# Attention loop of a hybrid encoder layer: another order of turns, copies, root and w_out rows

**Trace summary.** How to read it: one execution, slowest core, us unless ns; L and a number is a source line. 1 busy time by engine, 2 the same in 40 slices (tenths; PEclk the granted TensorE clock), 3 DMA queues, 4 the chain that set the end, 5 groups by cost and what they waited for, 6 DMA issues and landing times. The chain is left out here.

```text
span 1020.9 us, 11985 instructions; the slowest of 8 cores (1013.7 to 1020.9 us)
## 1 busy us (share of the span) xinstructions
PE 975.8 (96%) x4461; PEld 797.2 (78%) x4461; DVE 704.9 (69%) x901; ACT 439.7 (43%) x652; POOL 374.9 (37%) x203
## 2 busy tenths in 40 slices
PE   5999999999999999999999999999999999897886
PEld 5888888888888888877788888887777887566664
DVE  5895886767766766666778767742887657567675
ACT  6751543243243243243333334641337224485562
POOL 0227666645645645315454134100100140034453
PEclk9999999999999999999999999999999999999998
DMA  8204243422423422399973335003335685289970
GB/s 246 84 1 134 83 155 93 134 83 93 136 81 93 145 72 93 104 309 304 313 187 96 93 93 154 1 1 103 88 83 167 109 202 186 92 235 298 298 259 21
DMA packets 99931, 141.03 MB, mean 138 GB/s; under 512 B 20801, under 2 KB 69122, under 8 KB 98466
## 3 DMA queue, kind: packets, MB, share of 16 engines
q1 hardware_dynamic: 90658, 122.80, 40.6%
q10 hardware_dynamic: 9024, 17.30, 5.6%
q0 software_dynamic: 192, 0.16, 0.1%
HBM read 119.44 MB, written 20.81 MB: 137 GB/s over the span
## 5 line engine op out<-in xcount | busy, mean ns | idle before, releaser
L93 PE MATMUL bank<-b_hi,a_w_hi 128*128 128x512 f32 x560 | 217.9, 389 | 0.0
L94 PE MATMUL bank<-b_lo,a_w_hi 128*128 128x512 f32 x560 | 217.9, 389 | 0.0
L95 PE MATMUL bank<-b_hi,a_w_lo 128*128 128x512 f32 x560 | 217.9, 389 | 0.0
L93 PE MATMUL bank<-down_hi,act_hi 128*128 128x512 f32 x308 | 120.2, 390 | 2.9 <-DVE down_lo L828 2.5
L95 PEld LDWEIGHTS bank<-b_hi,a_w_lo 128*128 128x128 f32 x560 | 105.1, 188 | 21.9
L94 PEld LDWEIGHTS bank<-b_lo,a_w_hi 128*128 128x128 f32 x560 | 105.1, 188 | 21.8
L93 PEld LDWEIGHTS bank<-b_hi,a_w_hi 128*128 128x128 f32 x560 | 105.1, 188 | 21.7
L95 PE MATMUL bank<-down_hi,act_lo 128*128 128x512 f32 x308 | 120.0, 389 | 0.0
L94 PE MATMUL bank<-down_lo,act_hi 128*128 128x512 f32 x308 | 119.9, 389 | 0.0
L803 POOL TENSOR_TENSOR down_sum<-down,down 128x1024 f32<-128x1024 f32 (+1 forms) x30 | 74.4, 2483 | 106.6 <-DVE down_lo L828 96.2
L351 POOL TENSOR_TENSOR a_w_sum<-raw_up 128x512 f32<-128x512 f32 x50 | 72.6, 1465 | 106.5 <-PE bank L95 47.2
(11 more groups left out here) (295 smaller groups left out, 1844.2 us busy)
## 6 DMA issues: line engine op xcount, KB each, us to landing
raw_act<-act_scratch ACTq DMA_DIRECT2D x30, 512.0 KB, 6.4
act_scratch<-act_sums SPq DMA_DIRECT2D x11, 1280.0 KB, 4.5
proj_raw<-w_in SPq DMA_DIRECT2D x48, 256.0 KB, 5.9
raw_up<-w_up SPq DMA_DIRECT2D x11, 1024.0 KB, 7.6
f_down<-w_down SPq DMA_DIRECT2D x11, 1024.0 KB, 14.9
f_raw<-w_gate SPq DMA_DIRECT2D x11, 1024.0 KB, 13.4
f_raw<-w_up SPq DMA_DIRECT2D x11, 1024.0 KB, 16.4
raw_gate<-w_gate SPq DMA_DIRECT2D x10, 1024.0 KB, 6.8
```

Source lines behind the costliest of these rows:

```text
L93: pe.matmul(out, w_hi, r_hi, start=first, stop=False)
L94: pe.matmul(out, w_hi, r_lo, start=False, stop=False)
L95: return pe.matmul(out, w_lo, r_hi, start=False, stop=last)
```

**Timings so far.**

| what | value |
|---|---|
| time, median of 3 runs | 1022.59 us (1022.13 to 1022.78) |
| the profiled execution | 1022.72 us, slowest core's span 1020.9 us |
| TensorE busy | 96% of the span |
| loop on TensorE, from the last state sums to the last w_out product | 854.75 to 898.5 us |
| TensorE's other waits from 850 to 930 us: on a maximum, on y_ml | 0.7 us, 0.4 us |
| ScalarE's table loads for the head norm's root, between two exponentials | 2 x 1.28 us |
| splitting a quarter of chunk 0: ScalarE high part, VectorE low part | 1.06 us, 1.23 us |
| chain that ended last, from 850 us: share of the loads of w_down | 35.8% |
| chain: SyncE's issues after the last w_out product | 898.54 to 909.72 us, then such a load to 924.13 us |
| granted TensorE clock, 855 to 920 us | 1.00 |

**Task.**

```python
def reference(x, ...):
    x = x + 0.5 * swiglu(rmsnorm(x, norm_ffn1), w1_gate, w1_up, w1_down)
    h = rmsnorm(x, norm_mix)
    c_ml, v_ml, o_ml, g_ml, q_na, k_na, v_na = jnp.split(h @ w_in, SPLITS, axis=-1)
    y_ml = mlstm_mixer(c_ml, v_ml, o_ml, g_ml + b_gates, ...)   # 4 heads x 128, both directions
    y_na = na_mixer(q_na, k_na, v_na, gq_na, gk_na, rpb)        # 8 heads x 64, 8x16 window
    x = x + jnp.concatenate([y_ml, y_na], axis=-1) @ w_out
    x = x + 0.5 * swiglu(rmsnorm(x, norm_ffn2), w2_gate, w2_up, w2_down)
    return rmsnorm(x, norm_final)

# end of mlstm_mixer
    hs = h_fwd + h_bwd
    hn = rmsnorm(hs, gn)                     # over the 128 of a head
    return sigmoid(o) * hn
# heart of na_mixer
    p = softmax(q_r @ k_win + bias)
    return p @ v_win
```

**Modification.** The first turn comes ahead of the state sums on TensorE, and `absorb(1)` follows step 0's turn on VectorE. The values of each pair of heads get a bank (or part) of their own and are copied when the pair is done, where two pairs shared one copy. The Sqrt of the head norm comes after the last exponential, and y_ml, its transposes and its copy later. The products of w_out's rows go one row at a time: pairs 0 and 1 in steps 5 and 6, y_ml's rows after the last values, the third pair's row in `finish` before the wait on the last copy, the last pair's row after it. Chunk 0's splitting moves to the end of the loop.

```diff
@@ -1592,7 +1592,9 @@
     local = lambda h: banks[6 + h // 2][:, (h % 2) * (MLD + 1):(h % 2 + 1) * (MLD + 1)]
     score_bank = banks[5]
     main_bank, rest, left = lambda n: banks[2 + n % MAIN], banks[4][:, 0:P], banks[5][:, 0:P]
-    turn_main, out_bank, y_bank = lambda n: banks[n % 2], banks[6], banks[7]
+    turn_main = lambda n: banks[0 if n < 3 else n % 2]
+    out_bank = lambda pair: banks[(6, 7, 6, 4)[pair]]
+    y_bank = banks[3]
 
 
     SUM_BANKS = (6, 7, 1)
@@ -1720,33 +1722,33 @@
             act.activation(probs_t[:, n % 2, 0:4], turn_main(n)[:].rearrange("p (b q) -> p b q", q=P), ACT.Copy)\
                .then_inc(n_t_scalar, 1)
 
-        def read_values(group):
-            act.wait_ge(n_out, 4 * group + 4)
+        def read_values(pair):
+            act.wait_ge(n_out, ROWS * (pair + 1))
             for h in range(2):
-                rows = out_bank[heads[h], :].rearrange("d (a r q) -> d a r q", a=2, r=ROWS)
-                act.activation(y_na[heads[h], 2 * group:2 * group + 2].rearrange("d a (r q) -> d a r q", r=ROWS),
-                               rows[:, :, :, heads[h]][:, :, :, ::-1], ACT.Copy).then_inc(n_read, 1)
+                rows = out_bank(pair)[heads[h], 0:ROWS * P].rearrange("d (r q) -> d r q", r=ROWS)
+                act.activation(y_na[heads[h], pair].rearrange("d (r q) -> d r q", r=ROWS),
+                               rows[:, :, heads[h]][:, :, ::-1], ACT.Copy).then_inc(n_read, 1)
 
         exponentials(act, 2)
         read_turned(0)
-        act.wait_ge(h_added, 2)
-        act.activation(h_squares[:], hs[:], ACT.Square).then_inc(squared, 1)
-        for n in range(STEPS):
-            if n == 4:
-                read_values(0)
+        for n in range(STEPS - 1):
             if n and n + 2 < STEPS:
                 exponentials(act, n + 2)
-            if n + 1 < STEPS:
-                read_turned(n + 1)
+            read_turned(n + 1)
             if n == 1:
+                act.wait_ge(h_added, 2)
+                act.activation(h_squares[:], hs[:], ACT.Square).then_inc(squared, 1)
+            if n == STEPS - 3:
                 act.wait_ge(mean_ready, 1)
                 act.activation(h_root[:], h_meansq[:], ACT.Sqrt).then_inc(root_ready, 1)
-            if n == 4:
-                act.wait_ge(y_turned, 1)
-                act.activation(y_ml_t[:].rearrange("p h t -> p (h t)"), y_bank[:], ACT.Copy).then_inc(y_read, 1)
-            if n >= 4:
-                prefetch.high(act, 0, [n - 4])
-        read_values(1)
+            if n in (2, 4, 6):
+                read_values(n // 2 - 1)
+        prefetch.high(act, 0, [0])
+        act.wait_ge(y_turned, 1)
+        act.activation(y_ml_t[:].rearrange("p h t -> p (h t)"), y_bank[:], ACT.Copy).then_inc(y_read, 1)
+        prefetch.high(act, 0, [1, 2])
+        read_values(PAIRS - 1)
+        prefetch.high(act, 0, [3])
 
     def take_state(dve, j):
 
@@ -1876,22 +1878,23 @@
 
         maxima(dve, 2)
         normalise(dve, 1)
+        read_turned(0)
+        normalise(dve, 2)
         absorb(0)
-        absorb(1)
-        read_turned(0)
-        for n in range(STEPS):
-            if n + 2 < STEPS:
+        for n in range(STEPS - 1):
+            if n and n + 2 < STEPS:
                 normalise(dve, n + 2)
             if n + AHEAD < STEPS:
                 maxima(dve, n + AHEAD)
-            if n + 1 < STEPS:
-                read_turned(n + 1)
+            read_turned(n + 1)
             if n == 0:
+                absorb(1)
+            if n == 2:
                 dve.wait_ge(squared, 1)
                 dve.tensor_reduce(h_sumsq[:], h_squares[:], AX.X, ALU.add).then_inc(summed, 1)
                 dve.wait_ge(summed, 1)
                 dve.tensor_scalar(h_meansq[:], h_sumsq[:], 1.0 / MLD, EPS, ALU.mult, ALU.add).then_inc(mean_ready, 1)
-            if n == 2:
+            if n == STEPS - 3:
                 dve.wait_ge(root_ready, 1)
                 dve.reciprocal(h_rstd[:], h_root[:]).then_inc(rstd_ready, 1)
                 dve.wait_ge(rstd_ready, 1)
@@ -1899,8 +1902,7 @@
                 for h in range(MLH):
                     dve.scalar_tensor_tensor(out=y_ml[:, h], in0=hs[:, h], scalar=h_rstd[:, h:h + 1], in1=sh.o[:, h],
                                              op0=ALU.mult, op1=ALU.mult).then_inc(y_ready, 1)
-            if n >= 4:
-                prefetch.low(dve, 0, [n - 4])
+        prefetch.low(dve, 0, range(4))
 
     def own_queries_and_keys(pe):
         pe.wait_ge(sh.w_qk_loaded, 32)
@@ -2016,12 +2018,12 @@
             own_scores(pe)
             scores(pe, 1)
 
-    def mix_rows(pe, half, rows, first, last_row):
-        for k in rows:
-            source = y_ml_t[:, k] if k < MLH else y_na[:, k - MLH]
-            last = pe.matmul(mix_bank[half][:], source, prefetch.mix[:, k, half * BANK:(half + 1) * BANK],
-                             start=(k == first), stop=(k == last_row))
-        return last
+    MIX_ORDER = (MLH, MLH + 1, *range(MLH), MLH + 2, MLH + 3)
+
+    def mix_row(pe, half, k):
+        source = y_ml_t[:, k] if k < MLH else y_na[:, k - MLH]
+        return pe.matmul(mix_bank[half][:], source, prefetch.mix[:, k, half * BANK:(half + 1) * BANK],
+                         start=(k == MIX_ORDER[0]), stop=(k == MIX_ORDER[-1]))
 
     def tensor(pe):
         def sums(d):
@@ -2039,11 +2041,11 @@
             pe.wait_ge(n_scaled, n + 1)
             if n == 0:
                 sh.wait_read(pe, sh.first_v + NC - 2)
-            if n == 1:
+                pe.wait_ge(weighted_ready, DIRS)
+            if n == 3:
                 pe.wait_ge(h_added, DIRS)
-            if n >= 2:
-                pe.wait_ge(n_t_scalar, n - 1)
             if n:
+                pe.wait_ge(n_t_scalar, n if n < 3 else n - 1)
                 pe.wait_ge(n_t_vector, n)
             for b in range(WINB):
                 out = turn_main(n)[:, b * P:(b + 1) * P] if b < 4 else left
@@ -2056,47 +2058,51 @@
             pe.wait_ge(n_t_vector, n + 1)
             if n == 0:
                 pe.wait_ge(h_added, 1)
+            if n == 2:
+                pe.wait_ge(h_added, DIRS)
             if n == 4:
                 pe.wait_ge(n_read, 2)
             for b in range(WINB):
-                last = pe.matmul(out_bank[:, (n % 4) * P:(n % 4 + 1) * P], sh.v_na[:, b, pair * P:(pair + 1) * P],
+                last = pe.matmul(out_bank(pair)[:, r * P:(r + 1) * P], sh.v_na[:, b, pair * P:(pair + 1) * P],
                                  probs_t[:, n % 2, b], start=(b == 0), stop=(b == WINB - 1))
             last.then_inc(n_out, 1)
 
         scores(pe, 2)
+        turn(0)
         sums(0)
         sums(1)
-        turn(0)
         for n in range(STEPS):
             if n + AHEAD < STEPS:
                 scores(pe, n + AHEAD)
             if n + 1 < STEPS:
                 turn(n + 1)
-            if n == 3:
+            if n == 5:
+                pe.wait_ge(prefetch.mix_loaded[1], 32)
+                pe.wait_ge(n_read, 4)
+                pe.wait_ge(n_max, 2 * STEPS)
+                for half in range(HALVES):
+                    mix_row(pe, half, MLH)
+            if n == 6:
+                for half in range(HALVES):
+                    mix_row(pe, half, MLH + 1)
                 pe.wait_ge(y_ready, MLH)
                 for h in range(MLH):
                     last = pe.transpose(y_bank[:, h * P:(h + 1) * P], y_ml[:, h], ident[:])
                 last.then_inc(y_turned, 1)
-            if n == 5:
-                pe.wait_ge(y_read, 1)
-                pe.wait_ge(prefetch.mix_loaded[0], 32)
-                mix_rows(pe, 0, range(MLH), 0, KD - 1)
-            if n == 6:
-                pe.wait_ge(n_max, 2 * (STEPS - 1))
-                mix_rows(pe, 1, range(MLH), 0, KD - 1)
-            if n == 7:
-                pe.wait_ge(n_read, 2)
-                pe.wait_ge(prefetch.mix_loaded[1], 32)
-                for half in range(HALVES):
-                    mix_rows(pe, half, range(MLH, MLH + 2), 0, KD - 1)
             values(n)
+        pe.wait_ge(y_read, 1)
+        pe.wait_ge(prefetch.mix_loaded[0], 32)
+        for half in range(HALVES):
+            for k in range(MLH):
+                mix_row(pe, half, k)
 
     phase = Phase(sync, gpsimd, scalar, vector, tensor)
     phase.m_all = m_all
     phase.scalar_queries, phase.scalar_keys, phase.scalar_weights = scalar_queries, scalar_keys, scalar_weights
     phase.vector_first, phase.vector_second, phase.vector_third = vector_first, vector_second, vector_third
-    phase.tensor_within, phase.tensor_beside, phase.mix_rows = tensor_within, tensor_beside, mix_rows
-    phase.y_ready = ((y_read, 1), (n_read, 4))
+    phase.tensor_within, phase.tensor_beside, phase.mix_row = tensor_within, tensor_beside, mix_row
+    phase.y_ready = ((y_read, 1), (n_read, 2 * PAIRS))
+    phase.third_ready = (n_read, 2 * (PAIRS - 1))
     phase.mix_bank = mix_bank
     return phase
 
@@ -2341,10 +2347,13 @@
```

(5 more changed lines are left out.)

**Outcome.** The edit saved 1.1% of the run time.

The changed kernel takes 1011.77 us against 1022.68 us in the same comparison: ratio 0.9889, 95% interval 0.9866 to 0.9911, so some 11 us less. (Both medians hold one disturbed run; the ratio leaves these out.) The profiled execution took 1009.88 us, its slowest core's span is 1008.1 us. The forecast was faster by 7.5 us; the time lies just under its range of 1012 to 1019.5 us.

What follows compares the result with a forecast made beforehand. TensorE bounds the kernel up to the last w_out product, then DMA: chunk 3 about 9 us sooner (7.2 plus 5, less about 3), the rest about 5, so 7.5 us between them: 1022.6 - 7.5 = 1015.1 us, range 1012 to 1019.5.

Steps and rivals of the forecast that it cites:

- Where the time is made: After the last w_out product: DMA feeds the second FFN, queues idle at 885:890 us, busy at 905:910; the end follows the loads.
- TensorE's waits in the loop, 6.4 us, to fall to 1: Attention loop on TensorE: about 1 us of 6.4 us of waits left, so the last w_out product ends some 5 us sooner.
- The products of y_ml's rows of w_out, moved behind the last values: End of the loop: two products of 3.60 us now follow the last values, so the copies come 7.2 us sooner, plus 5.
- Less 3 us: Chunk 3's issue: about 3 us lost, as a quarter of chunk 0 is split after the last copy and chunk 3 needs its buffer.
- More than 5 and less than 9 us: End of the kernel: chunk 3 issued about 9 us sooner, the rest about 5, so the end moves in between, by 7.5 us.
- the forecast's own sentence: Start of the second FFN's loads: chunk 3's 2 MB take some 8 us, closing the gap between chunk 3 and the rest.
- the cap: End of the kernel: with the queues full from chunk 3 on, it moves by less than 9 us.
- The rival: Loop: late root and second absorb hold VectorE, turns wait, the loop loses more than 6.4 us; 1025 us, slower given 0.05.

**Why the prediction was wrong in size.**

The main cause: the second FFN is paced by DMA, which gives about 300 GB/s a core once the stream of weights runs, and the change brings the first issue of this stream forward. SyncE issues the loads in a fixed order: final_norm (0.5 MB) and chunk 3 (2 MB of gate and up weights) once the last values of the attention are copied, the others once the last row of w_out is multiplied. The first issue moved from 894.87 to 882.70 us (medians of the eight cores), by 12.2 us; the last matmul moved by 12.4 us, and the time fell by 11 us (ratio 0.9889, interval 0.9866 to 0.9911). With the whole change in place and only these loads held back to about their old time, the kernel took 1024.67 us, the kernel before beside it 1024.16.

- *Where the time is made.* Right: the forecast said that the queues are idle until the last copy and full soon after it, and that the end hangs on the loads. Moving chunk 3's load in the old kernel ahead of the wait for that copy, with nothing of the change, gave 1017.68 us, 0.9939 of before.
- *TensorE's waits in the loop, 6.4 us, to fall to 1.* Right. The wait on the transposed probabilities fell from 4.3 to 0.9 us, those on a maximum, on y_ml and on the last copy went, 0.4 us on the first absorb (the division of the state sums) came. The first load that waits for the product with w_out goes out 6.4 us sooner (898.64 and 892.21 us), where the forecast had some 5.
- *The products of y_ml's rows of w_out, moved behind the last values, bring the copy forward by 7.2 us more.* Right, a little less: with those rows alone put back (7.03 us of matmuls) the first issue came 6.4 us later (889.10 and 882.70 us) and the kernel took 1018.21 us, 0.9945 of before. So they are about half of the gain, and the rest of the change, the shorter waits above all, the other half.
- *Less 3 us, because chunk 3 needs chunk 0's buffer, which is split late.* Too large, and hardly felt. Chunk 3 went out 2.3 us after the first issue (885.00 and 882.70 us), in the old kernel 0.4 us, so the delay is 1.9 us. The stream begins with final_norm, which needs only the copy, and on the profiled core DMA was already moving it (262 GB/s at 886:887 us). How much of the 1.9 us reached the end the runs don't separate: with y_ml's rows put back, the first issue was 5.8 us sooner than before and chunk 3 only 3.9, and the time fell by about 5.6 us, but the interval (4.0 to 7.3 us) holds both; the last matmul moved by 5.8.
- *More than 5 and less than 9 us, since chunk 3 moves by 9 and the rest by 5; so 7.5.* The step that failed. It put the end between two events, and only the start of the stream counted: the last matmul moved by 12.4 us, more than chunk 3 (10.3) and far more than the loads behind w_out's product (6.4). In the old kernel with chunk 3 alone issued early, the first load after w_out's product went out no sooner (898.98 for 898.64 us), and still the time fell by some 6 us, as much as the first issue moved (5.65 us). The reason was in the forecast's own sentence: what is queued first, 2.5 MB, keeps the queues nearly busy until the rest is issued, so an end of the product 5 us sooner earns nothing of its own. The forecast gave chunk 3's 2 MB some 8 us, for which it showed no row; on the profiled core the second of its two loads landed 10 us after its issue. Without the 3 us and the cap, the forecast's own terms, 7.2 and 5, gave 12.2 us, which is what the first issue moved. That they meet so closely is in part luck, since the runs split it into 6.4 and 5.8.
- *The rival: the root of the head norm, now late, and the second absorb, now inside step 0, hold VectorE and so delay the turns.* It did not happen. On ScalarE the table load for the root now stands at 876.25 us, behind the last exponential, and y_ml is ready with no wait of TensorE's. A second load ahead of the FFN's norm (at 896.70 us before) fell away too, since the table was still the root's.

That TensorE is busy for 96% of the span was no guide: on the profiled cores it had 15.1 us of waits in the second FFN, and now has 7.9. About 300 GB/s at a busy share near 1.00 is what the queues gave in every kernel run here. The Trainium skill, "DMA: Bandwidth & Descriptors", section "Where 436 GB/s comes from", gives some 358 GB/s as one core's limit at HBM, half of what its stack has; the windows here stay under it, at 281 to 333 GB/s over 10 us each from 910 to 970 us in the changed kernel.

**What to carry to other kernels.**

When the next stage is fed by a full DMA stream and waits for it, find the one instruction that releases the stream's first load, and order the engines ahead of it so that this instruction comes first; work that it doesn't need goes behind it. Sum by that event, and check that what is released first is large enough to bridge to the next release; here a later release that moved within the bridge was worth nothing. An order that leaves an engine's total work and end unchanged can still be worth most of its length: here 7 us of matmuls moved past one copy gave nearly 6 us. Look also at how much waiting the stage has left, since an earlier start can give back little more than that: in the changed kernel it is 7.9 us on the profiled core.

**What the runs showed of the hardware that was not expected.**

The length of the stream hardly depended on how it began. From first to last issue it took 75.0 us before, 76.1 in the changed kernel, 75.9 with the loads held, 76.4 with chunk 3 first and 76.7 with y's rows put back (medians of the eight cores), though in one of these chunk 3 went ahead of final_norm and in another all was released almost at once.

A load took some 2.5 to 3.5 us from its issue to the full rate, and a short one issued 2.3 us ahead of it did not hide this (slowest cores). In the changed kernel final_norm was issued at 884.19 us and chunk 3 at 886.48. The queues moved 193 and 262 GB/s at 885:886 and 886:887 us, fell to 71 and 59 GB/s (shares of 0.22 and 0.30) at 887:888 and 888:889, between final_norm and the bulk of chunk 3, and moved 272 GB/s at 0.99 at 889:890. In the old kernel with chunk 3 early, its load was issued at 890.64 us; the queues were idle until 892, at 83 GB/s over 892:894 and at 237 GB/s and 0.92 over 894:896.
